# Gram products of even and odd heads issued alternately, into both banks at once

**Trace summary.** How to read it: one execution, slowest core, us unless ns; L and a number is a source line. 1 busy time by engine, 2 the same in 40 slices (tenths; PEclk the granted TensorE clock), 3 DMA queues, 4 the chain that set the end, 5 groups by cost and what they waited for, 6 DMA issues and landing times. The chain is left out here.

```text
span 1114.9 us, 16955 instructions; the slowest of 8 cores (1088.4 to 1114.9 us)
## 1 busy us (share of the span) xinstructions
PE 968.5 (87%) x7294; PEld 848.0 (76%) x7294; DVE 626.4 (56%) x759; ACT 259.0 (23%) x394; POOL 278.5 (25%) x211
## 2 busy tenths in 40 slices
PE   1999999999999977789974899998989986778987
PEld 1999999999999967689973578786877764445544
DVE  6544454445534567475774455363543408969997
ACT  3211111011111122122432121120201106345553
POOL 0423323242234325300351000002200303313442
PEclk9999999999999998889995587685956958979999
DMA  7232333323332223133204100002200309967981
GB/s 228 63 97 87 95 96 95 88 69 109 95 93 83 91 76 103 47 131 111 68 1 127 62 1 6 1 11 66 71 6 2 105 5 293 330 206 260 319 314 47
DMA packets 34914, 115.96 MB, mean 104 GB/s; under 512 B 5768, under 2 KB 6664, under 8 KB 34840
## 3 DMA queue, kind: packets, MB, share of 16 engines
q1 hardware_dynamic: 31624, 105.40, 29.5%
q0 software_dynamic: 3072, 9.44, 2.9%
q10 hardware_dynamic: 144, 0.04, 0.0%
HBM read 113.99 MB, written 0.87 MB: 103 GB/s over the span
## 5 line engine op out<-in xcount | busy, mean ns | idle before, releaser
L242 PE MATMUL ring_f<-f_nh,wide_hi_f 128*128 128x260 f32 x704 | 199.7, 284 | 9.3 <-DVE f_nl L313 7.9
L244 PE MATMUL ring_f<-f_nh,wide_lo_f 128*128 128x260 f32 x704 | 199.5, 283 | 0.0
L243 PE MATMUL ring_f<-f_nl,wide_hi_f 128*128 128x260 f32 x704 | 198.9, 283 | 0.0
L228 DVE CAST wide_hi_f<-wide_raw 128x1024 fp32r<-128x1024 f32 (+1 forms) x68 | 47.2, 695 | 192.9 <-PE ring_f L244 192.9
L242 PEld LDWEIGHTS ring_f<-f_nh,wide_hi_f 128*128 128x128 f32 x704 | 133.2, 189 | 10.2 <-issue 8.6
L243 PEld LDWEIGHTS ring_f<-f_nl,wide_hi_f 128*128 128x128 f32 x704 | 133.1, 189 | 0.0
L244 PEld LDWEIGHTS ring_f<-f_nh,wide_lo_f 128*128 128x128 f32 x704 | 133.1, 189 | 0.0
L230 DVE TENSOR_TENSOR wide_lo_f<-wide_raw,wide_hi_f 128x1024 fp32r<-128x1024 f32 (+1 forms) x68 | 127.6, 1877 | 2.3
L242 PE MATMUL ring_f<-f_hh,wide_hi_f 128*128 128x260 f32 x352 | 99.7, 283 | 1.1 <-POOL f_hl L446 1.1
L243 PE MATMUL ring_f<-f_hl,wide_hi_f 128*128 128x260 f32 x352 | 99.3, 282 | 0.0
L244 PE MATMUL ring_f<-f_hh,wide_lo_f 128*128 128x260 f32 x352 | 99.3, 282 | 0.0
(11 more groups left out here) (348 smaller groups left out, 1965.5 us busy)
## 6 DMA issues: line engine op xcount, KB each, us to landing
wide_raw<-in_up SPq DMA_DIRECT2D x44, 512.0 KB, 3.8
stream_raw<-in_up SPq DMA_DIRECT2D x28, 512.0 KB, 6.4
wide_raw<-in_w_in SPq DMA_DIRECT2D x27, 512.0 KB, 3.8
stream_raw_early<-in_up SPq DMA_DIRECT2D x16, 512.0 KB, 5.0
wide_raw<-in_down SPq DMA_DIRECT2D x16, 448.0 KB, 3.3
stream_raw<-in_down SPq DMA_DIRECT2D x13, 512.0 KB, 5.1
stream_raw_early<-in_down SPq DMA_DIRECT2D x9, 512.0 KB, 5.2
wide_raw<-in_down SPq DMA_DIRECT2D x8, 512.0 KB, 3.6
```

What stands on the lines that cost most here:

```text
L228: self.nc.vector.tensor_copy(hi, raw).then_inc(self.rounded, 1)
L242: self.nc.tensor.matmul(out, wh, hi[:, k, c], start=k == 0, stop=False)
L243: self.nc.tensor.matmul(out, wh, lo[:, k, c], start=False, stop=False)
L244: return self.nc.tensor.matmul(out, wl, hi[:, k, c], start=False, stop=k == kn - 1)
```

**Starting point.**

- time, median of 3 runs: 1118.24 us (1114.2 to 1124.0)
- span of the profiled execution, slowest core (3): 1114.9 us
- spans of the 8 cores: 1088.4 to 1114.9 us
- mean granted TensorE clock, core 3: 0.880
- PE (TensorE) busy: 968.5 us (87%)
- DVE (VectorE) busy: 626.4 us (56%)
- ACT (ScalarE) busy: 259.0 us (23%)
- POOL (GpSimd) busy: 278.5 us (25%)
- Gram products (L1257), busy of PE in 605 to 850 us: 33.86 us

**Task.**

```python
def step(S, inp):
    r_t, w_t, k_t, v_t, kk_t, a_t = inp
    sa = jnp.einsum('bhvk,bhk->bhv', S, -kk_t)
    S = (S * w_t[:, :, None, :] + sa[..., None] * (kk_t * a_t)[:, :, None, :]
         + v_t[..., None] * k_t[:, :, None, :])
    return S, jnp.einsum('bhvk,bhk->bhv', S, r_t)
```

**Modification.** The two rounds of an even and an odd head become one step of TensorE: it waits until the round before has been read, so that both banks are free, and issues the products of even and odd heads by turns, each head's into its own bank. The step of the odd round is then empty. The count of finished rounds is raised once for each head, behind its last product. VectorE's part is unchanged.

```diff
--- before.py
+++ after.py
@@ -1242,21 +1242,26 @@
             for u in range(2):
                 if c.i:
                     pe.wait_ge(self.x_ev[u], c.level0 * 2 + c.i)
-        if c.round0 + n >= 2:
-            pe.wait_ge(self.ev, c.round0 + n - 1)
-        bank = self.bank[(c.round0 + n) % 2]
+        if n >= self.TR and (n - self.TR) % 2:
+            return
+        after = n + (n >= self.TR)
+        if c.round0 + after >= 2:
+            pe.wait_ge(self.ev, c.round0 + after - 1)
+        bank = lambda m: self.bank[(c.round0 + m) % 2]
         if n < self.TR:
             src = (self.bf[:, :, 0:T], self.kf[:, :, 0:T], self.B["pw"][:, V0:V0 + FT, c.cols])[n]
             for f in range(FT):
-                mm = nc.tensor.transpose(bank[0:T, f * P:f * P + P], src[:, f], self.M["ident"])
-        else:
-            g = (n - self.TR) % 4
-            src, po = (self.bf if g < 2 else self.kf), g % 2 * DH
-            moving, w = (self.ar[:, c.side], c.T) if n < self.TR + self.ST else (self.ry, c.own[1])
-            for f in range(FT):
-                mm = nc.tensor.matmul(bank[0:c.T, f * P:f * P + w], src[po:po + DH, f, 0:c.T], moving[po:po + DH, f, 0:w],
-                                      start=True, stop=True)
-        mm.then_inc(self.mm, 1)
+                mm = nc.tensor.transpose(bank(n)[0:T, f * P:f * P + P], src[:, f], self.M["ident"])
+            mm.then_inc(self.mm, 1)
+            return
+        src = self.bf if (n - self.TR) % 4 < 2 else self.kf
+        moving, w = (self.ar[:, c.side], c.T) if n < self.TR + self.ST else (self.ry, c.own[1])
+        for f in range(FT):
+            for u in range(2):
+                r = slice(u * DH, u * DH + DH)
+                mm = nc.tensor.matmul(bank(n + u)[0:T, f * P:f * P + w], src[r, f, 0:T], moving[r, f, 0:w], start=True, stop=True)
+                if f == FT - 1:
+                    mm.then_inc(self.mm, 1)
 
     def dve_gram(self, dve, c, n):
         nc, T = self.nc, c.T
```

**Effect.** Run time stayed within half a per cent, down by 0.47%.

The changed kernel takes 1110.62 us (median of 20 runs, 1107.54 to 1156.84) against 1116.38 us for the kernel before beside it; the ratio is 0.9953 with a 95% interval of 0.9935 to 0.9971, that is 5.2 us less (3.2 to 7.3). The highest times of both medians come from runs disturbed by a lower clock on one die, and the ratio leaves those out. The profiled execution has a span of 1105.6 us, on core 2.

A forecast was written before the change was run, and what follows sets the result against it. It took TensorE, nearly gapless in fixed order at 1.2 GHz, to bound the chunk heads. Terms 1.15 + 1.15 + 0.6 + 2.7 - 0.4, about 5 us of 1118, gave 1113 us, range 1102 to 1120.

The forecast's parts named there:

- A pair would take about 2.2 us: In chunk heads at TensorE's lower clock: alternating halves throughout brings two rounds, 4.1 us or 3.09 us back to back, to 2.2.
- The wait for both banks ahead of a chunk's first pair: Before each chunk's first pair, TensorE must wait until vt is copied out, costing about 0.85 us.
- First chunk, 1.15 us saved: Head of the first 128-token chunk: bf pair saves about 1 us, kf pair 0.9 less 0.7; 1.1 to 1.2 in all.
- Second chunk, 1.15 us saved: Head of the second 128-token chunk: the same saving as in the first, 1.1 to 1.2 us.
- Third chunk, 0.6 us: Head of the third 128-token chunk: the copy of vt comes later, so only 0.6 us is saved.
- Last chunk, 2.7 us: Last chunk's head: the second head's kf round moves ahead of the state products and two ry pairs shrink, saving about 2.7 us.
- Sample chunk, 0.4 us lost: The sample chunk of 8 tokens loses 0.4 us by its waits.
- Slower by pairs that gain nothing over the seam: Alternation adds nothing to the overlap where two rounds meet; waits cost about 1.5 us a chunk, time 1124 us.
- A higher clock by fuller rows, 15 us: In the chunk heads: fuller array rows bring the higher clock back earlier, gaining some 15 us.

**Why the prediction was right, and where terms of it were not.**

The main cause: products of the even heads use array rows 0 to 63 and those of the odd heads rows 64 to 127, and issued by turns they run together. With only the alternation taken out (place, count and waits kept) the kernel took 1120.31 us, ratio 1.0026 to the kernel before, against 0.9953 with it. The difference, 0.7% or about 8 us, is the whole gain and more; some 3 us of it are state products that fell at a lower clock. At a granted clock of 0.50 throughout, the four heads take 86.1 us before, 79.5 with the alternation and 85.9 without it. With both products of a turn put into the same rows, the banks still alternating, a pair took 3.78 us instead of 2.08 and the kernel 1129.3 us. So alternating banks give nothing without alternating rows; alternating rows into one bank was not run.

The Trainium skill ("TensorE: Matmul & The Clock Gate", Part 3, "The mechanism") says that a weight load overlaps products in flight only where its row group is another one. The pace of the products agrees: from one half their records start 0.21 us apart, and by turns two start in 0.21 us. The weight-load records do not show it by themselves, since from one half too a load is recorded as starting some 5 ns after the product before it, whose end the profile only models. The Trainium skill gives up to 2x for a contraction of 64 or less ("TensorEngine Tiling (Array Packing)", Overview); here 3.78 / 2.08 is 1.8x.

Point by point, the prediction was 1113 us by a sum of 5 us. The time came out as forecast, but the share of the chunks did not. Lengths of a head below are those at a granted clock of 0.50 throughout, where nothing but the change differs:

- A pair would take about 2.2 us where two rounds took 3.1 to 4.1. It took 2.08 us at the lower clock. Right.
- The wait for both banks ahead of a chunk's first pair would cost 0.85 us. TensorE stood idle 0.78 us in the first, second and last chunk and 1.85 us in the third, where VectorE's attention steps come ahead of the copy of vt. Its length was right for three of the four.
- First chunk, 1.15 us saved: 1.6 us (16.6 to 15.1). A little small.
- Second chunk, 1.15 us saved, 1 us of it by the bf pair: this step failed. The head got 0.3 us shorter (20.0 to 19.7). The prediction took the second chunk for a copy of the first, where the order puts attention work between the two bf rounds. In the second they already stood back to back, and the odd round also ran together with the first state product, as TensorE's rows of core 4 before show:

```profile
685.75 2.45 PE L1257 MATMUL m_bank<-rw_ar,rw_bf 64*128 64x128 f32 x13
687.80 0.47 PE L1400 MATMUL m_bank<-rw_s_mid,rw_ar 64*128 64x64 f32 x1
688.00 0.42 PE L1257 MATMUL m_bank<-rw_ar,rw_bf 64*128 64x128 f32 x1
688.06 0.42 PE L1400 MATMUL m_bank<-rw_s_mid,rw_ar 64*128 64x64 f32 x1
688.22 0.63 PE L1257 MATMUL m_bank<-rw_ar,rw_bf 64*128 64x128 f32 x2
688.78 0.69 PE L1401 MATMUL m_bank<-rw_vt,rw_nkg 128*128 128x64 f32 x2
```

  From the start of the bf pair to this last row it takes 3.03 us, and 2.33 us after the change, so the pair saves 0.7 us and its later start, 0.85 us, eats that up. What the second chunk gained came from the kf pair: from its start to the first product of the inverse it took 3.31 us instead of 3.74.
- Third chunk, 0.6 us: 1.4 us (22.1 to 20.7), so this term was less than half of what came. Before the change attention work stood between the two rounds of both pairs, bf and kf, so both went from 4.1 to 2.08 us. The mean of 8 cores, 0.7 us less state products (10.9 to 10.1), comes near 0.6 only by luck: these heads had a granted clock of 0.60 before and 0.56 after.
- Last chunk, 2.7 us: 3.3 us (27.3 to 24.0). With the change in this chunk alone it was the same 24.0 us.
- Sample chunk, 0.4 us lost: from the first operation of the stage to the start of the next chunk's operands it takes 15.8 us instead of 15.5 (means of 8 cores). The cores before spread from 14.7 to 15.9, and with the sample chunk left as it was the mean was 15.7, so this loss is not shown.
- Together the four heads lose 6.6 us at the lower clock, where the prediction had 5.6, and the kernel lost 5.2 us (3.2 to 7.3). That the sum came so near is in part luck: the second chunk's miss hid what the first, the third and the last gave beyond their terms.
- Slower by pairs that gain nothing over the seam, by 6 us: with the halves one after the other the kernel was 0.26% (3 us) slower than before, and its interval reaches from 0.9999 to 1.0053.
- A higher clock by fuller rows, 15 us: it did not come from the change. The granted clock in 600 to 900 us stayed at 0.73, mean of 8 cores, and the state products of the heads at 30.1 us against 30.7. But that clock was to be had: with the wait for vt taken away by an eighth bank they took 22.3 us, and the kernel 1094.25 us. With the wait kept and filled by transposes that nobody reads they took 23.7 us, and the kernel 1099.49 us. About 11 us thus hang on the clock. The remaining 4 to 5 us are near the 5.0 us of idle time that the timeline shows (0.77 + 0.78 + 0.78 + 1.85 + 0.78); that they are the wait's length is argued from this and not shown.

That the gap opened by the merged step held the clock down was my theory once the eighth bank had brought so much, and it fell in part: the same transposes in the kernel before, which has only 0.9 us of such idle time on its profiled core, also brought the state products down, from 30.7 to 24.9 us on the four cores 0 to 3. In both kernels these products got more of the higher clock with full-width work added ahead of them. Whether its amount, its width or its moment does it stays open, and so does how much of the gain of taking the wait away comes from closing the gap and how much from the denser pair. An eighth bank in the kernel before was not run.

**What to carry to other kernels.**

Products that contract over 64 rows should be issued by turns from the lower and the upper half; look in the trace for a seam where two such groups meet and already overlap, because it shows that there is a gain, and look in each stage for how many seams there already are before multiplying by the number of stages. Give the merged step as many empty banks as it writes: one more bank took this kernel from a ratio of 0.9953 to 0.9811. Compare stages at the same granted clock before a mean over cores is set against a term of a sum: here a mean of 0.7 us stood for 1.4. And price a change on TensorE also by the clock that the work behind it gets: taking away a wait of 5.0 us in all gained about 16.

**What the runs showed of the hardware that I had not expected.**

- Transposes that nobody reads (four, 0.6 to 1.06 us, or eight, 1.0 to 1.9 us, in the third chunk), put ahead of the Gram products, raise the clock for the products behind them: the 32 state-product records of the third chunk went from 9.9 us to 6.5 us (mean of 8 cores), and the kernel from 1110.62 to 1099.49 us. The Trainium skill ("TensorE: Matmul & The Clock Gate", Part 1) says that a hardware monitor watches how busy the array is and gates its clock between 1.2 and 2.4 GHz. Around the third chunk's bf pair, on one core each, the granted clock was 0.50 without the transposes and 1.00 with them, so work that nobody reads can raise it. Yet TensorE, recorded as busy for 9.00 of 9.00 us with state products, stayed at 0.50 in the changed kernel.
- Eight products from the same half, 128 columns of weights and 128 moving, take 3.78 us at the lower clock; with halves alternating, 2.08 us; with halves in turn, 3.09 us. The seam alone thus gives two fifths of the whole overlap (0.69 of 1.70 us).
- State products in which 64-row and 128-row products take turns take 0.69 us for two records at the lower clock and 0.43 us at the higher one.
